# Hybrid retention and mixture-of-experts layer on 8 cores: reordered first loads, pooling per tile, and the last retention tiles interleaved with the output projection

**Trace summary.** The page is one execution under the profiler, slowest core; times in us unless marked ns, Lnnn a source line. Parts: engine busy times, 40 slices in busy tenths (PEclk is TensorE's granted clock), DMA queues, the critical chain, the costliest instruction groups (busy, mean ns, idle before and its releaser), DMA issues.

```text
span 1282.7 us, 16376 instructions; the slowest of 8 cores (1211.1 to 1282.7 us)
## 1 busy us (share of the span) xinstructions
PE 763.2 (59%) x5260; PEld 517.5 (40%) x5260; DVE 603.8 (47%) x1145; ACT 302.6 (24%) x462; POOL 408.4 (32%) x428
## 2 busy tenths in 40 slices
PE   0006679797983666566543495776689778884000
PEld 0004345454542443344332373554556556663000
DVE  0053667473656354655546352332344334443667
ACT  0204364544332222222210121111111211211112
POOL 1011213231210021221233544433446555555422
PEclk9999879898986677777756798878879888988555
DMA  9980323131050057251440369999989999823994
GB/s 167 189 177 18 83 50 83 35 75 33 1 109 24 33 105 150 66 107 50 83 67 0 62 117 200 188 184 207 182 183 199 210 209 194 167 57 116 248 294 172
DMA packets 46769, 156.99 MB, mean 122 GB/s; under 512 B 19290, under 2 KB 20058, under 8 KB 39392
## 3 DMA queue, kind: packets, MB, share of 16 engines
q0 software_dynamic: 35168, 117.66, 49.2%
q1 hardware_dynamic: 11520, 38.29, 8.6%
HBM read 250.88 MB, written 61.87 MB: 244 GB/s over the span
## 4 chain that ended last, share of the span: by engine, by line
PE 32%; DMA 31%; DVE 16%; issue 11%; ACT 5%; POOL 2%; another core or an unknown queue 1%; DVEq 1%; SPq 0%; POOLq 0%; ACTq 0%
DMA ytok<-M 16%; PE pp L366 6%; PE pp L531 5%; DMA M<-u2d,M 5%; PE pp L607 5%; DMA M<-x 5%; PE pp L376 4%; DMA M<-ytok 4%; PE pp L540 2%; DMA u2d<-M 2%; DVE M L1187 2%; PE pp L620 2%; DVE M L1008 2%; PE pp L593 2%; DVE M L981 1%
## 5 line engine op out<-in xcount | busy, mean ns | idle before, releaser
L607 PE MATMUL pp<-M 128*128 128x256 bf16 x1504 | 207.4, 304 | 6.7 <-issue 5.4
L607 PEld LDWEIGHTS pp<-M 128*128 128x128 bf16 x1504 | 163.0, 110 | 42.2 <-issue 8.8
L1187 DVE SCALAR_TENSOR_TENSOR M<-pp,M,G 128x1024 f32<-128x1024 f32 x94 | 116.6, 1279 | 112.7 <-DMA ytok<-M 106.8
L1258 POOL TENSOR_TENSOR RC<-RC 128x1 f32<-128x1 f32 x64 | 67.6, 1056 | 292.6 <-DVE RC L837 292.3
L1367 POOL DMA_INDIRECT ytok<-M x94 | 95.1, 1012 | 205.2 <-DVE M L1187 187.5
L593 PE MATMUL pp<-RC,M 128*128 128x128 bf16 x752 | 67.1, 254 | 99.7 <-DMA M<-u2d,M 86.6
L776 ACT ACTIVATE M<-pp 128x1024 bf16<-128x1024 bf16 x47 | 48.1, 1024 | 272.8 <-PE pp L593 236.2
L366 PE MATMUL pp<-M 128*128 128x512 bf16 x384 | 100.3, 410 | 13.6 <-ACT M L656 13.6
L1352 POOL DMA_INDIRECT M<-u2d,M x94 | 96.4, 1026 | 32.2 <-issue 25.6
L593 PEld LDWEIGHTS pp<-RC,M 128*128 128x128 bf16 x752 | 57.4, 115 | 119.6 <-issue 114.9
L1202 DVE TENSOR_TENSOR M<-pp,M 128x512 bf16<-128x512 f32 x47 | 32.5, 691 | 148.2 <-PE pp L607 71.8
(11 more groups left out here) (191 smaller groups left out, 1226.8 us busy)
## 6 DMA issues: line engine op xcount, KB each, us to landing
M<-w POOLq DMA_DIRECT2D x32, 1536.0 KB
M<-x SPq DMA_DIRECT2D x32, 512.0 KB, 4.2
M<-w_ada POOLq DMA_DIRECT2D x12, 1024.0 KB, 11.3
M<-ytok SPq DMA_DIRECT2D x16, 512.0 KB, 8.1
M<-ytok POOLq DMA_DIRECT2D x16, 512.0 KB, 27.6
out<-M SPq DMA_DIRECT2D x16, 512.0 KB, 3.4
M<-w_in POOLq DMA_DIRECT2D x5, 1024.0 KB, 53.1
u2d<-M POOLq DMA_DIRECT2D x16, 256.0 KB, 3.0
```

Source lines behind the costliest of these rows:

```text
L607: q = pe.matmul(pb(2 + a)[:, fc * 256:(fc + 1) * 256], lhsT=ws[sl][:, k, fc * 128:(fc + 1) * 128], rhs=uTg[s % 2][:, k, :], start=(k == 0) ...
L1187: dve.scalar_tensor_tensor(out=yst[n % 4], in0=pp(2 + tt), scalar=gslot[:, col:col + 1], in1=gate_b, op0=ALU.mult, op1=ALU.mult).then_inc( ...
L1258: pool.tensor_tensor(out=stat[:, c0 + 3:c0 + 4], in0=stat[:, c0 + 3:c0 + 4], in1=negh[:, 0:1], op=ALU.pow).then_inc(g_rs, 1)
```

**Starting point.**

- median of 3 runs: 1286.01 us (1285.28 to 1321.48)
- profiled execution, time: 1284.3 us
- its span on the slowest core (core 1): 1282.7 us (cores: 1211.1 to 1282.7)
- TensorE busy: 763.2 us, 59%
- VectorE busy: 603.8 us, 47%
- GpSimd busy: 408.4 us, 32%
- ScalarE busy: 302.6 us, 24%
- moved by DMA: 156.99 MB, mean 122 GB/s

**Task.**

```python
ada = silu(c) @ w_ada + b_ada                    # 6 x 1024: shift1, scale1, gate1, shift2, scale2, gate2
u = layer_norm(x) * (1 + scale1) + shift1
q, k, v, g, p = split(u @ w_in)                  # five blocks of 512 columns
qr, kr = rotary(q, cos, sin), rotary(k, cos, sin) * 128 ** -0.5
r = retention(qr, kr, v)                         # 4 heads of 128, chunks of 128 tokens, running state
ret_out = silu(g) * group_norm(r) * ret_gn_w
pool_out = (trailing_mean(p, (2, 4, 8, 16)) - p) @ w_pool * pool_scale
mix = concat(ret_out, pool_out) @ w_out
x = layer_norm(ALPHA * x + gate1 * mix) * ln1_w + ln1_b
u2 = layer_norm(x) * (1 + scale2) + shift2
y = sum over the two chosen experts of weight * (silu(u2 @ w1) * (u2 @ w3)) @ w2    # 32 experts of width 256
out = layer_norm(ALPHA * x + gate2 * y) * ln2_w + ln2_b
```

**Change tried.**

1. First loads. `x` gets four buffers for its first four tiles, so these are loaded with no wait. SyncE's order is: cols, x tile 0, ident, small, positions 0 to 511, x tiles 1 to 3, perm, both pooling matrices, positions 512 to 1023, mask, x tiles 4 and 5, the remaining positions, then the other x tiles. `w_pool` goes between the third and the fourth block of `w_in`.
2. Angles. Block 0 is computed by VectorE ahead of the first norms, block 1 in tile 0 of the loop. Blocks 2 and 3 are computed by GpSimd, a quarter of a block in each of tiles 2 to 9. The sines follow block by block.
3. Pooling per tile. `pool_block` becomes `pool_out(t)` in each tile: four matmuls of 128 columns into one bank and one copy. The factor `pool_scale` moves from that copy into the scaling of `w_out`.
4. Next block's transposes. `xT` of block b + 1 runs in four pieces between the projections of tile i = 3 of block b, with ScalarE's copies of them; V and G of that tile go ahead of them.
5. Ada chunks 4 to 11 run in tiles 3 to 7, out of four buffers. `w_out` is loaded in tile 10, the first gate is broadcast in tile 12, and `w_out` is scaled in tiles 13 to 15.
6. On VectorE `norm_in` of a retention tile moves to the start of the next tile, and the two sine products of the rotation follow both cosine products.
7. The last four retention tiles and the other three gates run in the first four iterations m of the output loop. In iteration m TensorE issues `out_proj(m + 1)` ahead of the transposes of an earlier tile. The second norm of tiles 0 to 5 runs in iterations 4 to 6, two tiles each (`second`), that of tile m - 1 in iteration m from 7 on. Logits alternate between two banks. The three first expert weights are issued in iteration 6.
8. Final norm: `f_add` waits for the accumulating loads in groups of four tiles, not two.

The core of the diff:

```diff
-        xin = [B(S0 + 4096 + i * 1024, 1024) for i in range(2)]
+        xin = [B(S0 + 4096 + i * 1024, 1024) for i in range(2)] + [B(S0 + 9472 + i * 1024, 1024) for i in range(2)]
-        pooled = B(S0 + 8448, 1024, BF16, "p (n g t) -> p n g t", n=4, g=4)
+        pooled = [B(S0 + 8448 + i * 256, 256, BF16, "p (g t) -> p g t", g=4) for i in range(2)]
+        ada_at = {3: [4], 4: [5], 5: [6, 7], 6: [8, 9], 7: [10, 11]}
+        second = [[], [], [], [], [0, 1], [2, 3], [4, 5]] + [[m - 1] for m in range(7, 17)]
...
-            def pool_block(b):
-                pe.wait_ge(a_pooled, 4 * b + 4)
+            def pool_out(t):
+                pe.wait_ge(a_pooled, t + 1)
+                bank(4)
                 for g in range(4):
-                    bank(4)
-                    pe.matmul(pb(4), lhsT=wpool[:, g, :], rhs=pooled[:, :, g, :], start=True, stop=True).then_inc(mm_wp, 1)
+                    q = pe.matmul(pb(4)[:, hsl[g]], lhsT=wpool[:, g, :], rhs=pooled[t % 2][:, g, :], start=True, stop=True)
+                q.then_inc(mm_wp, 1)
+                bank_done[4] = (a_cathi, t + 1)
...
+                    if nxt_x:
+                        xT(b + 1, 0)
                     kq_proj(b, KB, i)
+                    if nxt_x:
+                        xT(b + 1, 1)
-                        pe.wait_ge(d_amat, 48)
+                        pe.wait_ge(d_amat, 64)
                     band(t)
+                    if nxt_x:
+                        xT(b + 1, 2)
                     kq_proj(b, QB, i)
+                    if nxt_x:
+                        xT(b + 1, 3)
+                    pool_out(t)
...
             out_proj(0)
-            out_proj(1)
-            pe.wait_ge(d_rc, 48)
-            for t in range(NT):
-                u2_T(t)
-                if t + 2 < NT:
-                    out_proj(t + 2)
-                logits(t)
+            for m in range(17):
+                if m < 4:
+                    s = 12 + m
+                    scores(s)
+                    tok_proj(s, VB, (a_v, s + 1)).then_inc(mm_v, 1)
+                    tok_proj(s, GB, (a_sg, s + 1)).then_inc(mm_g, 1)
+                    kv(s)
+                    ret_out(s)
+                if m + 1 < NT:
+                    out_proj(m + 1)
+                if m < 4:
+                    roT(12 + m - 1)
+                    if m:
+                        gate_T(m, 4)
+                        gate_rows(m, (4, 4))
+                if m == 4:
+                    roT(15)
+                    pe.wait_ge(d_rc, 48)
+                for u in second[m]:
+                    u2_T(u)
+                for u in second[m]:
+                    logits(u)
...
# act_prog, tile t of the loop
+                    act.wait_ge(mm_wp, t + 1)
+                    act.activation(out=cat[t][:, 4:8, :], in_=pb(4).rearrange("p (g t) -> p g t", g=4), func=AF.Copy).then_inc(a_cathi, 1)
+                    if b < 3 and i < 3:
+                        a1(4 * b + 4 + i + (1 if i else 0))
...
                     if b < 3 and i == 0:
                         a1(4 * b + 5)
+                    if t == 0:
+                        sin_part(1)
...
# pool_prog
+                    if 2 <= t < 10:
+                        ang_quarter(2 + (t - 2) // 4, (t - 2) % 4)
...
-                if t == 1:
+                if m == 6:
                     pool.wait_ge(mm_roT, 16)
-                    for s in range(3):
-                        load_w(s)
+                    for n in range(3):
+                        load_w(n)
...
# sp_prog
+            x_load(0)
             sp.dma_start(out=ident, in_=c_ident).then_inc(d_const, 16)
             sp.dma_start(out=sm, in_=c_small).then_inc(d_const, 16)
-            sp.dma_start(out=permf, in_=c_perm).then_inc(d_const, 16)
-            sp.dma_start(out=pos_all, in_=pos.partition_broadcast(128)).then_inc(d_pos, 16)
+            sp.dma_start(out=pos01[:, 0:512], in_=pos[:, 0:512].partition_broadcast(128)).then_inc(d_pos[0], 16)
+            for t in range(1, 4):
+                x_load(t)
+            sp.dma_start(out=permf, in_=c_perm).then_inc(d_amat, 16)
```

583 lines of the change are left out of this document (331 added, 252 removed).

**Effect.** New time over old: 0.915, so faster.

The changed kernel took 1180.15 us in the median of 10 runs (1167.60 to 1196.97), the kernel before 1284.66 (10 runs): a ratio of 0.915, with a 95% interval of 0.910 to 0.919. In some executions of any of these kernels some cores run at a lower granted clock and take longer; the ratios leave such executions out, and the table of the experiments leaves such cores out where they change a mark. The forecast was 1170, with a range of 1128 to 1208.

What follows compares the result with a forecast made beforehand. Gains had to come from the first three stages (657.0 us), bound by load turns, TensorE in the loop, and a ring of waits: -9 - 15 - 8 - 85 + 3 = -114, from 1284.3 to 1170, range 1128 to 1208.

Steps and rivals of the forecast that it cites:

- The front: Start through tile 1: loads take turns, x5 lands near 99, angles follow, tile 1 ends at 121.3 for 130.60; gain 9.
- Both signs named for this step: Start of the loop: first projection at 65 to 73 us, first band product at 83 to 90.
- Tiles 2 and 3 and their boundary: Main loop: pooling per tile and the next block's transposes inside tile 3 bring 39.6 us to 25; gain 15.
- Blocks 1 to 3: Main loop: two boundaries gain 16.4, less gate broadcast 3.76, one more chunk 1.3, GpSimd's angles 3; gain 8.
- chunks 8 and 9: Main loop: sign that these w_ada chunks run without a wait over 2 us.
- The third stage: Retention tiles beside output projections: output tiles of 9.0 us, a 15 us stall on a u2 store, 210.5 for 295.2; gain 85.
- Rival A: First loads: SyncE's queue gets bandwidth, not turns, so tile 1 ends at 95, 26 earlier; total 1144; chance 0.2.
- Rival B: Third stage: TensorE stays at the lower clock between waits, 10.4 us per output tile; total 1199; chance 0.24.
- Rival C: Main loop: GpSimd's angle operations are so long that the kernel is slower; at 6.6 us each, 1317; chance 0.01.
- The prediction's other reading: Main loop: GpSimd's one-input angle operations cost near VectorE's 0.42, the delay falls away, sum some 2 us better.
- Rival D: Experts' stage: waits only for its transfers, so an earlier start leaves the end where it is; 1280; chance 0.03.
- Final norm: Last stage: accumulating loads waited for in fours, landing some 8 us later; loss 3 (0 to 8).

Runs made afterwards that it cites:

- Angle 1 early: Changed kernel with block 1's angles computed by VectorE while it waits for the mask, and one positions load fewer: ratio 0.917 to the kernel before.
- w_ada later: Changed kernel with GpSimd's loads of w_ada 4 to 6 issued within tile 0 instead of ahead of it: ratio 0.919 to the kernel before.
- old order: Changed kernel with SyncE's first loads (constants, permutation, positions) again ahead of x0 to x3: ratio 0.915 to the kernel before.
- no angles: Changed kernel with the angles of blocks 2 and 3 left out, four constant fills in place of GpSimd's eight quarters: ratio 0.924 to the kernel before.
- three tiny loads: Changed kernel with three extra, unread 8 KB loads in SyncE's queue ahead of x1: ratio 0.928 to the kernel before.
- projection behind: Changed kernel with the next tile's output projection again behind the second norm's transposes from m = 7 on: ratio 0.933 to the kernel before.
- four moves: Changed kernel with block 1's angles early, w_ada 4 to 6 later, expert weight loads spread, angle quarters ahead of the rotation: 1121.57 us, ratio 0.880.

**Why the prediction was right, and which of its steps missed.**

The forecast of 1170 is 10 us under the median and 3 over the profiled execution (1166.83), against which its sum was made. By that execution's rows the sum comes out as -17.0 (to tile 2) -13.5 (to tile 4) -0.1 (blocks 1 to 3) -88.5 (third stage) -2.0 (routing) +0 (experts) +3.6 (final norm) = -117.5, for -9 -15 -8 -85 + 3 = -114. Two terms were off by 8 us, in opposite directions, and that they cancel is luck. The closeness of 3 us owes to it.

- *The front, -9 for -17.0.* Right in kind, too pessimistic in size. The turn was well sized (7.1 and 7.8 us from x1 to x3, and packets one for one between the queues), but the count began too late: x3 came at 46.64 for 52, the projections at 63.06 for 69. Of the later turns, the five small loads from perm to the mask took 28.2 us, 5.6 each, and x5 came at 90.12 for 99. Both signs named for this step were missed on the early side: the first projection (65 to 73) and the first band product, at 75.01 for 83 to 90. Everything behind x5 was as foretold: the angles, the sine, the copy, and TensorE waiting for it. "Angle 1 early" and "w_ada later" confirm that chain by taking it apart. What the step did not see is that the load order hardly counts: put back, it costs 1 us at P1 and P4. With the old order P1 is still 11.6 us sooner than before (112.4 for 124.0). That gain must come from other parts of the front, such as the four x buffers and the one angle block, not two, ahead of tile 0; these weren't undone one by one.
- *Tiles 2 and 3 and their boundary, -15 for -13.5.* Right, and in the median of the cores P1 to P4 is 36.2 us for 50.3. Which part is the pooling per tile and which the transposes inside tile 3, no run tells.
- *Blocks 1 to 3, -8 for 0.* **This step failed.** On core 1 the stretch kept its length, so 8 us are missing there; in the median of the cores P4 to P15 grew by 3.0 us, with the scatter by up to 5.9, and 11 to 14 are missing. The forecast said that the quarters "hold back the root behind" them "by some tenths" and took 3 us. The rows show 3.35 us at one root, and the runs 6.9 to 9.8 us for all quarters, 4.7 to 7.6 of them for their place. That is 4 to 7 us of what is missing.

  Without any angles P4 to P15 is 172.8, 3.9 less than before, where by the forecast's terms 11 were to be had: another 7 us are missing that don't hang on GpSimd's angles. For these the forecast counted only what TensorE would no longer wait for: two boundaries with 7.6 us of idle time each, out of 24.8. That leaves 9.6, and with no angles it waited 15.0. Of these 15.0, 5.6 are waits of a second ada chunk in one tile for VectorE's bias addition to the first. The forecast gave them no price and named chunks 8 and 9 "without a wait over 2 us" as a sign; the longest such wait is 2.6 us in the changed kernel and 3.3 with no angles. Another 6.7 are for VectorE's rotation, and VectorE in turn waits 18.8 us for ScalarE's copies of K and Q between 145 and 215 us. ScalarE's program has the transposes' copies and the norms' sums in those tiles, which the forecast called covered by TensorE and priced with 2 of gain if they were not. No run spread the chunks or moved ScalarE's work, so how these 7 us divide stays open.
- *The third stage, 210.5 for 206.7.* Right, and nearly by its parts: output tiles of 9.0 for 9.1, a stall of 15 on the u2 store for 11.2. The granted clock, expected over 0.8, was 0.91 in two steady tiles. The runs divide the gain: 26 us for the retention tiles beside the projections, 21.5 for the projection ahead of the transposes from m = 7 on; the other 38 of the 85.8 (305.5 less 219.7) weren't undone one by one, so that the sum's other terms are confirmed by their total alone.
- *Rival A, loads by bytes*, fell with the three tiny loads. *Rival B, a ring at the lower clock with 10.4 us per tile*, didn't come: 9.1 here, 9.3 in the median of the cores. What the run with the projection behind shows at 12.5 is another ring, with the wait for VectorE back in it. *Rival C*: GpSimd's angle operations took 1.27 us with two inputs, as the row taken for them. With one input the casts took 0.61 to 1.07, the scaling 0.69 and the comparisons 1.50 to 1.94, for 0.43, 0.49 and 0.43 on VectorE (L861 to L877). So the quarters were about of the size forecast. The prediction's other reading, one-input operations near VectorE's 0.42 and no delay, did not come: the comparisons took over three times VectorE's, and the root was delayed. *Rival D, the gain lost behind*, didn't come; routing and experts took 509.9 us for 507.4 in the median of the cores, and of four moves' 49.4 us at the last logits the ratio shows 0.922 - 0.880 = 0.041 of 1274, 53 us.
- *Final norm, +3 for +3.6.* Right, and by its parts: VectorE's first addition waited 25.09 us for 18.27, and the rest of the stage took 3 us less. Waiting in pairs again wasn't run.

**What to carry to other kernels.**

Ask of a reordered list of transfers which one the last wait hangs on, and count to that one: here the projections began 14 us sooner by the new order, and all but 1 of them were lost at the next tile, which waited for a load further down and for work queued behind it. A background load is cheap or dear by what it stands in front of: the eight angle quarters cost 6.9 us or more between the rotation and the root, and the larger part of it was their place; three weight loads stall nothing when no store stands behind all of them. Work that is packed more densely can also bring a wait that was not there before: a second ada chunk in the same tile waits for the bank of the first. When a stage has a new bound, look at its trace for work that can use the new idle time: VectorE's idle time before the mask took the angle block that had become the longest wait.

**What was not expected of the hardware.**

Three loads of 8 KB held a queue up by 20.6 us in the median of the cores, beside a second queue full of 1 MB loads, and the delay was nearly gone again by x5, once that second queue had run low for a while. The routing and experts' stage of one unchanged program took 509.9 us in one profiled execution and 517.2 in another, in the median of the cores, at a granted clock of 0.83 over the span in both; whole times alone would have hidden the gains of 5 to 15 us that the marks show.
